# Modulation columns of layers two to four moved from TensorE steps to VectorE row sums

## The diff under test

The modulation of layers two, three and four no longer goes through TensorE. The host passes their matrices transposed, as 48 blocks a layer of 128 output features by 1,024 inputs (512 KB), and the conditions repeated on all partitions. For each block and each condition, VectorE multiplies the block by the condition's row and sums along the row into one column of `mods`; the bias is added after each 16 blocks. Blocks whose context value is not used are done for the latents alone (`n` is 1), which makes 224 passes for 144 blocks. The two block buffers and the condition rows share the room of the old step buffers. Some waits are added where the products' room is used by others.

```diff
-        for L, down0, down1 in ((0, range(0, 8, 2), range(6)), (2, (0, 4), ())):
-            if L == 2:
-                places += [(("mlstm", 1, e), self.proj[1][-1]) for e in range(1, 9)]
-                places += [(("proj", 2, e), self.proj[2][e // 2]) for e in range(4, 12)]
-            places += [(("hidden", L, f), self.gu[L, f // 2][1]) for f in range(12)]
-            places += [(("down", L, 0, f), self.down[L, 0][f]) for f in down0]
-            places += [(("hidden", L, f), self.gu[L, f // 2][1]) for f in range(12, 22)]
-            places += [(("down", L, 1, f), self.down[L, 1][f]) for f in down1]
-        assert len(places) == 4 * 3 * KD
+        assert len(places) == 3 * KD
...
+    def mod_blocks(self):
+
+        plan = [(("down", 0, 0, f), self.down[0, 0][f], 2 - f % 2) for f in range(KD)]
+        plan += [(("down", 0, 1, f), self.down[0, 1][f], 2) for f in range(KD)]
+        plan += [(("proj", 1, e), self.proj[1][e // 2], 1) for e in range(4, 24)]
+        plan += [(("hidden", 1, f), self.gu[1, f // 2][1], 1) for f in range(3, 12)]
+        plan += [(("down", 1, 0, f), self.down[1, 0][f], 1) for f in (1, 3, 5, 7)]
+        plan += [(("hidden", 1, f), self.gu[1, f // 2][1], 1) for f in range(13, 22)]
+        plan += [(("down", 1, 1, f), self.down[1, 1][f], 1) for f in (0, 2, 4)]
+        plan += [(("proj", 2, 4 + i), self.proj[2][2 + i // 2], n) for i, n in enumerate((1, 2, 1, 2, 2, 2, 2, 1))]
+        plan += [(("links", 2, g, i), self.outp[2][0] - 1, 1) for g in range(GROUPS) for i in (3, 4)]
+        plan += [(("out", 2, e), self.outp[2][e // 2], 1 + e % 2) for e in range(6)]
+        plan += [(("down", 2, 0, f), self.down[2, 0][f], 2) for f in range(KD)]
+        plan += [(("down", 2, 1, f), self.down[2, 1][f], 2) for f in range(KD)]
...
+        rest = MOD_BLOCKS * 3 - len(places)
+        for e in range(4, 8):
+            for _ in range(rest * (e - 3) // 4 - rest * (e - 4) // 4):
+                self.block_at.setdefault(("proj", 3, e), []).append(len(places))
...
+    def block(self, u):
+
+        l4, j = 1 + u // MOD_BLOCKS, u % MOD_BLOCKS
+        return l4, j, 2 if l4 == 2 or j < 16 else 1
...
+    def block(u):
+        if u >= 2:
+            sp.wait_ge(*m.block_summed.at(0, u - 2))
+        sp.dma_start(m.block_slot(u), m.A["p_modulation_rows"][u // MOD_BLOCKS, u % MOD_BLOCKS]).then_inc(m.block_in[u % 2], 16)
...
+    def modulation_block(u, place):
+
+        l4, j, n = m.block(u)
+        dve.wait_ge(m.block_in[u % 2], 16 * (u // 2 + 1))
+        if u % MOD_BLOCKS == 0 and l4 < 3:
+            dve.wait_ge(*m.condition_made.end(l4 - 1))
+        if n == 2 and u:
+            dve.wait_ge(*m.block_summed.at(0, max(0, u - 2) if m.spread(place) else u - 1))
+        for v in reversed(range(n)):
+            o = m.products(u, place) if v else m.block_slot(u)
+            i = stt(out=o, in0=m.block_slot(u), scalar=1.0, in1=m.condition_rows()[:, v, :], op0=ALU.mult, op1=ALU.mult,
+                    accum_out=m.mods[:, l4, v, j:j + 1])
+        i.then_inc(m.block_summed.sem, 1)
+        if j % 16 == 15:
+            dve.wait_ge(*m.block_summed.at(0, u))
+            y = m.mods[:, l4, 0:n, j - 15:j + 1]
+            b = cols[:, L_TAB[l4], B_MOD + j - 15:B_MOD + j + 1].unsqueeze(1).to_broadcast([P, n, 16])
+            tt(y, y, b, ALU.add).then_inc(m.biased.sem, 1)
+
     def modulate(*place):
         if place in m.mod_turn:
             bias(m.mod_turn[place])
+        for u in m.block_at.get(place, ()):
+            modulation_block(u, place)
...
     def even_normalised(n):
         t, b = (X, C)[n % 2], 4 + 2 * (n % 2)
+        dve.wait_ge(*m.block_summed.at(0, m.block_at["links", 2, n // 2, 4][-1]))
```

More of the change, by code:

```diff
@@ L85 @@
 SIDES = 2
+MOD_BLOCKS = 6 * KD
 class Signal:
@@ L203, in schedule @@
                 before = g + 6 if g >= 0 else 3
-                self.load_before.setdefault(before, []).append(s + SIDES)
+                self.load_before.setdefault(before, []).append(("step", s + SIDES))
             if s % KD == KD - 1:
                 self.mod_end[place] = s // KD
-        turns = [("proj", 0, 13), ("proj", 0, 23), ("hidden", 0, 8), ("down", 0, 0, 7), ("hidden", 0, 20), ("down", 0, 1, 6),
-                 ("mlstm", 1, 9), ("out", 2, 0), ("hidden", 2, 8), ("hidden", 2, 14), ("down", 2, 1, 0)]
@@ L209, in schedule @@
-        for third, place in enumerate(turns):
-            self.mod_turn[place] = third + 1
+        self.mod_turn = {("proj", 0, 13): 1, ("proj", 0, 23): 2}
+        self.mod_blocks()
+    def mod_blocks(self):
[11 more added lines that the diff above has]
+        plan += [(("down", 2, 1, f), self.down[2, 1][f], 2) for f in range(KD)]
+        self.block_at, places = {}, []
+        for place, g, n in plan:
+            for _ in range(n):
+                self.block_at.setdefault(place, []).append(len(places))
+                places.append(g)
+        rest = MOD_BLOCKS * 3 - len(places)
+        for e in range(4, 8):
+            for _ in range(rest * (e - 3) // 4 - rest * (e - 4) // 4):
+                self.block_at.setdefault(("proj", 3, e), []).append(len(places))
+                places.append(self.proj[3][e // 2])
+        assert len(places) == 3 * MOD_BLOCKS and rest >= 0, (len(places), rest)
+        first = self.load_before.setdefault(self.outp[0][3], [])
+        first += [("conditions", 0), ("block", 0), ("block", 1)]
+        for u, g in enumerate(places):
+            before = g + 5 if g == self.outp[2][0] - 1 else g + 6
+            if u == MOD_BLOCKS - 1:
+                self.load_before.setdefault(before, []).append(("conditions", 1))
+            if u + 2 < len(places):
+                self.load_before.setdefault(before, []).append(("block", u + 2))
@@ L348, in mod_bank, with block_slot, spread, products @@
     def mod_bank(self, third):
-        return self.bank[(4, 5, 4, 5, 4, 5, 4, 4, 4, 5, 4, 5)[third]]
+        return self.bank[(4, 5, 4)[third]]
+    def block_slot(self, u):
+        return self.side[:, 0, D * (u % 2):D * (u % 2) + D]
+    def spread(self, place):
+        return place[0] == "down" and place[1] in FAST and place[2] == 0
+    def products(self, u, place):
+        if self.spread(place):
+            return self.scr[:, D * (u % 2):D * (u % 2) + D]
+        return self.yT[:, 0:2, :].rearrange("p a n -> p (a n)")
+    def condition_rows(self):
+        return self.side[:, 1, :].rearrange("p (v k) -> p v k", v=2)
     def pair_rows(self, i):
@@ L447, in signals @@
         self.tile_done = S("weight_tile_multiplied", (0, self.item[-1].last_tile + 1))
-        self.consts, self.conditions = S("constants_set", (0, 9)), S("conditions_activated", (0, 4))
+        self.consts, self.conditions = S("constants_set", (0, 9)), S("conditions_activated", (0, 2))
         self.params_v, self.lam_exp = S("parameters_derived", (0, 9)), S("lambda_exponents", (0, 2))
-        n = 11 + PAIRS_OF_ROWS
-        self.stepped, self.mod_out, self.mod_turned = S("modulation_steps_multiplied", (0, 96)), S("modulation_rows_out", (0, n)), S(
+        n = 2 + PAIRS_OF_ROWS
+        self.stepped, self.mod_out, self.mod_turned = S("modulation_steps_multiplied", (0, 24)), S("modulation_rows_out", (0, n)), S(
             "modulation_turned", (0, n))
-        self.biased, self.gains = S("modulation_biased", (0, n)), S(
-            "norm_gains_made", (0, 2 + 2 * PAIRS_OF_ROWS), (1, 4), (2, 5), (3, 4))
+        self.biased, self.gains = S("modulation_biased", (0, 11 + PAIRS_OF_ROWS)), S(
+            "norm_gains_made", (0, 2 + 2 * PAIRS_OF_ROWS), (1, 3), (2, 5), (3, 3))
+        self.block_in = [nc.alloc_semaphore(f"modulation_block_loaded{s}") for s in range(2)]
+        self.condition_in, self.condition_made = S("condition_rows_loaded", (0, 16), (1, 16)), S("condition_rows_activated", (0, 1), (1, 1))
+        self.block_summed = S("modulation_blocks_summed", (0, 3 * MOD_BLOCKS))
         halves = [("first", half) for half in range(2)]
@@ L543, in step @@
         third, k = divmod(s, KD)
-        w = (m.A["w_mod"], m.A["mod_w_2"])[third // 6][third // 3 % 2]
+        w = m.A["w_mod"][0]
         if s >= 6:
@@ L552, in step, with condition_rows @@
         sp.dma_start(m.side[:, s % SIDES, :], w[k * P:(k + 1) * P, at:at + THIRD]).then_inc(m.side_filled[s % SIDES], 16)
+    def block(u):
+        if u >= 2:
+            sp.wait_ge(*m.block_summed.at(0, u - 2))
+        sp.dma_start(m.block_slot(u), m.A["p_modulation_rows"][u // MOD_BLOCKS, u % MOD_BLOCKS]).then_inc(m.block_in[u % 2], 16)
+    def condition_rows(blk):
+        if blk:
+            sp.wait_ge(*m.block_summed.at(0, MOD_BLOCKS - 1))
+        else:
+            sp.wait_ge(*m.stepped.end(0))
+        sp.dma_start(m.condition_rows(), m.A["p_condition_rows"][:, 2 * blk:2 * blk + 2, :]).then_inc(m.condition_in.sem, 16)
     def weights(g):
@@ L583, in sync_program @@
     for g in range(3, len(m.item)):
-        for s in m.load_before.get(g, ()):
-            step(s)
+        for kind, i in m.load_before.get(g, ()):
```

(48 more changed lines are left out.)

## The computation

```python
c_act, cc_act = jax.nn.silu(c), jax.nn.silu(c_ctx)
mod  = (c_act  @ w_mod[l] + b_mod[l])        # w_mod[l]: 1024 x 6144
modc =  cc_act @ w_mod[l] + b_mod[l]
sh1, sc1, g1, sh2, sc2, g2 = jnp.split(mod, 6, axis=-1)
x = x + g1 * mixer(rmsnorm(x, norm1_g[l]) * (1.0 + sc1) + sh1)
x = x + g2 * swiglu(rmsnorm(x, norm2_g[l]) * (1.0 + sc2) + sh2, ...)
# the same for the context with modc, where the layer still needs it
```

## The kernel as it stood

| | |
|---|---|
| time, median of three runs (lowest to highest) | 2196.87 us (2192.54 to 2202.58) |
| span of the profiled execution | 2193.0 us |
| TensorE matmul busy | 2079.4 us (95%) |
| VectorE busy | 1306.3 us (60%) |
| ScalarE busy | 1014.0 us (46%) |
| GpSimd busy | 414.4 us (19%) |
| chain that ended last, by engine | PE 78%, DVE 9%, ACT 7%, issue 3% |
| read from HBM | 306.91 MB, 140 GB/s over the span |

### Its profile

The page is one execution under the profiler, slowest core; times in us unless marked ns, Lnnn a source line. Parts: engine busy times, 40 slices in busy tenths (PEclk is TensorE's granted clock), DMA queues, the critical chain, the costliest instruction groups (busy, mean ns, idle before and its releaser), DMA issues.

```text
span 2193.0 us, 32660 instructions
## 1 busy us (share of the span) xinstructions
PE 2079.4 (95%) x13092; PEld 1694.3 (77%) x13092; DVE 1306.3 (60%) x2173; ACT 1014.0 (46%) x1811; POOL 414.4 (19%) x308
## 2 busy tenths in 40 slices
PE   6999899999999899999999999999999999978999
PEld 4666677978987776999965437798898777658999
DVE  4393657944963666655554434795497466546555
ACT  3434644523542646544553243453254356535443
POOL 1000416502521003000100241651253100000000
PEclk9999999999999999999999899999999999989999
DMA  9663023563466435456534002256344321213563
GB/s 339 222 226 115 20 78 117 181 205 131 173 215 218 132 96 192 152 161 209 171 115 173 1 1 82 92 207 197 115 174 154 120 77 58 77 39 120 170 211 116
DMA packets 271702, 310.06 MB, mean 141 GB/s; under 512 B 5568, under 2 KB 259648, under 8 KB 260288
## 3 DMA queue, kind: packets, MB, share of 16 engines
q1 hardware_dynamic: 266848, 303.33, 41.7%
q10 hardware_dynamic: 4704, 4.65, 0.7%
HBM read 306.91 MB, written 1.05 MB: 140 GB/s over the span
## 4 chain that ended last, share of the span: by engine, by line
PE 78%; DVE 9%; ACT 7%; issue 3%; DMA 1%; POOL 1%; ACTq 0%; SPq 0%; DVEq 0%; POOLq 0%
PE bank L722 78%; DVE weights_low L1507 2%; ACT weights_high L2292 1%; DVE scratch L1499 1%; PE bank L731 1%; DMA parameter_columns<-p_columns 1%; DVE big L1499 1%; DVE yT L1499 1%; DVE big L2017 0%; DVE input_low L1499 0%; ACT big L2809 0%; DVE xT L1499 0%; DMA modulation_slots<-w_mod 0%; DMA modulation_slots<-mod_w 0%; DVE token_sums L1877 0%
## 5 line engine op out<-in xcount | busy, mean ns | idle before, releaser
L722 PE MATMUL bank<-input_high,weights_high 128*128 128x256 f32 (+1 forms) x2336 | 751.6, 323 | 16.1 <-DVE weights_low L1507 6.5
L722 PE MATMUL bank<-input_high,weights_low 128*128 128x256 f32 (+1 forms) x2336 | 736.5, 317 | 0.0
L722 PE MATMUL bank<-input_low,weights_high 128*128 128x256 f32 (+1 forms) x2336 | 715.6, 317 | 5.8 <-DVE input_low L1499 5.2
L1507 DVE TENSOR_TENSOR weights_low<-weight_slots,weights_high 128x1024 fp32r<-128x1024 f32 (+2 forms) x344 | 391.5, 1177 | 205.0 <-ACT weights_high L2292 204.2
L722 PEld LDWEIGHTS bank<-input_high,weights_high 128*128 128x128 f32 x2336 | 441.3, 189 | 87.5 <-issue 37.3
L722 PEld LDWEIGHTS bank<-input_low,weights_high 128*128 128x128 f32 x2336 | 434.8, 189 | 43.2 <-DVE input_low L1499 9.9
L722 PEld LDWEIGHTS bank<-input_high,weights_low 128*128 128x128 f32 x2336 | 441.0, 189 | 33.1
L2292 ACT ACTIVATE weights_high<-weight_slots 128x1024 fp32r<-128x1024 f32 (+2 forms) x348 | 314.3, 950 | 160.8 <-PE bank L722 147.8
L1872 DVE TENSOR_TENSOR weights_low<-weight_slots,weights_high 128x512 fp32r<-128x512 f32 x216 | 231.9, 1092 | 27.8 <-ACT weights_high L2566 25.9
L722 PE MATMUL bank<-hidden_high,weights_high 128*128 128x256 f32 (+1 forms) x704 | 240.6, 342 | 0.6 <-DVE weights_low L1507 0.4
L722 PE MATMUL bank<-hidden_low,weights_high 128*128 128x256 f32 (+1 forms) x704 | 237.8, 338 | 0.0
(11 more groups left out here) (280 smaller groups left out, 2732.2 us busy)
## 6 DMA issues: line engine op xcount, KB each, us to landing
modulation_slots<-mod_w SPq DMA_DIRECT2D x48, 1024.0 KB, 7.1
modulation_slots<-w_mod SPq DMA_DIRECT2D x44, 1024.0 KB, 7.8
weight_slots<-w_gu SPq DMA_DIRECT2D x44, 1024.0 KB, 5.1
weight_slots<-ffn_w_in SPq DMA_DIRECT2D x44, 1024.0 KB, 5.1
weight_slots<-w_in SPq DMA_DIRECT2D x24, 1024.0 KB, 5.4
weight_slots<-w_down SPq DMA_DIRECT2D x16, 768.0 KB, 4.9
weight_slots<-ffn_w_out SPq DMA_DIRECT2D x16, 768.0 KB, 4.8
weight_slots<-od_w_in SPq DMA_DIRECT2D x12, 1024.0 KB, 5.0
```

The source lines that it names most:

```text
L722: return pe.matmul(o, w, r, start=start, stop=stop, skip_group_check=shared)
L1507: tt(m.w_low[:, g % 2, c], m.ring[:, g % SLOTS, c], m.w_high[:, g % 2, c].bitcast(F32), ALU.subtract).then_inc(m.low_made.sem, 1)
```

## Expected

The prediction took TensorE to set the pace where the change acts. Its terms, 78 - 18 - 6 - 9 - 8 = 37 us gained, gave 2160 us, with 2128 to 2192 us as the range.

## On the chip

The kernel needs nearly the same time, 0.47% more.

The changed kernel takes 2208.48 us, median of ten runs (2200.69 to 2212.89); the kernel before, ten runs beside it, 2198.72 us (2192.22 to 2202.67). The ratio of the two sets of runs is 1.0047, with a 95% interval of 1.0033 to 1.0060: slower by some 10 us, or 0.47%.

What follows compares the result with a forecast made beforehand.

Steps and rivals of the forecast that it cites:

- 78 us less a loss of 18 us: Whole kernel: about 72 us of steps and 6 us of turns and weight waits leave TensorE; 18 us lost in by-quarters runs.
- 23 us for the cost: VectorE's added passes: 6 us in layer two's feed-forward, 9 us in layer three's projection, some 8 us by later splits elsewhere.
- 6 in layer two's feed-forward: Layer two's feed-forward: a two-pass block adds 2.4 us of VectorE work, filling a 5.6 us tile pair; 6 us lost.
- 9 in layer three's projection: Layer three's projection: 13 two-pass blocks, 31 us, join 26.6 us of VectorE work in 64 us, two buffers; 9 us lost.
- 8 elsewhere: Second projection, attention links and last projection: later weight splits lose some 8 us.
- TensorE sets the pace where the change acts: Where the change acts: TensorE is busy in 95% of the span and makes 78% of the chain that ended last.
- half of the 36 us in the by-quarters runs would be lost: By-quarters runs, layers one and three: without 36 steps TensorE's work falls level with VectorE's; 18 of 36 us lost.
- the rest of the 78 us: Outside the by-quarters loss: what leaves TensorE in steps, turns and modulation-weight waits was counted as gained, before the passes' costs.
- The price of a pass, 1.2 us: VectorE's 224 passes over 1,024 elements: estimated at 1.2 us each from a 1,177 ns subtraction, 270 us in all.
- The way to the other side: Most of 103 block-carrying places: VectorE delays later splits a few us, eating the gain; about 2210 us, no separate chance.

## Looking back

### Why the prediction was wrong

The main cause: the 224 passes cost 51 us, because VectorE makes them ahead of the weight splits and rotary products that TensorE waits for, while the rest of the change, with 72 steps taken off TensorE, gave back only 41 us. With the passes cut to 8 of 1,024 elements, and everything else of the change in place, the kernel took 2157.05 us against 2194.57 us for the kernel before beside it (ratio 0.9814); with them whole it is 0.47% slower than the kernel before. The prediction had 78 us less a loss of 18 us, 60 us, for the gain and 23 us for the cost. Both terms failed, the cost by 28 us and the gain by 19 us, and together they are the 47 us between 37 us faster and 10 us slower.

- That the passes would cost 23 us in waits (6 in layer two's feed-forward, 9 in layer three's projection, 8 elsewhere) is the term that was sized worst: they cost 51 us. Layer two's feed-forward was 15 us longer with whole passes than with short ones (212.5 against 197.5 us); TensorE's waits for weight splits there were 13.8 us against 2.3 us. Layer three's projection was sized rightly: it cost 10.7 us (by the times of the same matmuls in the two traces), at its end, where VectorE's rotary products stand behind the last blocks; the attention links behind it cost 2.6 us. Where the prediction had 8 us, some 25 us are left: the starts of the second by-quarters runs, whose first splits stand behind the last blocks of the down tiles, 3 and 2 us, layer two's projection and mLSTM 2 to 5 us, layer four's projection and mixer 6 to 9 us (in two profiles each), and several stages 1 to 3 us each. Small differences of stages are not more than that: a stage with nothing changed in it differs by 2 to 6 us between profiles.
- That TensorE sets the pace where the change acts was the first step of the prediction, and it was too coarse. It held in the down tiles and in layer three's projection, where steps that were cut came back. In the by-quarters runs TensorE was full only because its steps filled it: a pair of weight items took 21.8 us with two steps in it and 21.5 us without, since VectorE is busy for 20.3 of these 21.5 us.
- That half of the 36 us in the by-quarters runs would be lost named the right limit, VectorE, and was too small a loss. With the 44 steps of the two by-quarters feed-forwards, some 40 us of TensorE, cut to a sliver in the kernel before, it gained 11 us. VectorE's busy time there had been read as work that can be moved closer together; a third of it is waiting for GpSimd, which cannot. With GpSimd's weight sums cut short, VectorE's busy time in a first run fell from 66.1 of 70.0 to 44.4 of 64.4 us, a pair without steps from 21.5 to 19.6 us, and the change became 29 us faster, the kernel before only 6 us.
- That the rest of the 78 us (72 us of steps and 6 us of turns and waits, for which the prediction shows no row) would return whole failed for the mLSTM too: its 8 steps filled idle time. The 28 steps outside the by-quarters feed-forwards gave back 18 us when cut. That makes 29 us for all 72 steps; where the other 12 of the 41 us come from (the columns' turns, the 1 MB loads) was not tried apart.
- The price of a pass, 1.2 us, was right for one alone: the median is 1219 ns. In part that was luck, since the 1,177 ns it was taken from is a mean over three widths of tile; the tiles of 1,024 columns by themselves took 1303 ns in the mean. That a pass can meet GpSimd was left out. 33 of the 224 passes, which began while an instruction of GpSimd was running, took 1.6 to 3.4 us, 39 us more together. The timeline of the kernel after in the links shows it (start us, us, engine), VectorE's passes and below GpSimd's sum:

```profile
1267.40 1.23 DVE L1599 SCALAR_TENSOR_TENSOR yT<-modulation_slots 128x1024 f32<-128x1024 f32 x1
1268.55 3.38 DVE L1599 SCALAR_TENSOR_TENSOR modulation_slots<-modulation_slots 128x1024 f32<-128x1024 f32 x1
...
1268.00 2.85 POOL L726 TENSOR_TENSOR yT<-yT,big 128x1024 f32<-128x1024 f32 x1 [3.60 <-ACT big L2820]
```

The second pass is 2.16 us longer than one alone, about as long as GpSimd's sum runs beside it. The Trainium skill, page "SBUF — State Buffer", section "Who interferes with whom", says that a VectorE instruction with two SBUF inputs contends with a GpSimd instruction that reads SBUF, and that the port pair they share is an exclusive lock. The trace agrees, here and in the splits of 0.68 us that take 1.78 us beside a sum. Eight passes in the links were lengthened so, 17 us together, but the kernel lost only 2.6 us there.

- The way to the other side that the prediction named, blocks that hold up later weight splits until the gain is eaten, is what happened, to the time that it gave (about 2210 us against 2208.48); it was given too little weight. That the time agrees so closely is in part luck: it sets a larger cost against a larger gain than the 51 and 41 us measured. And the cost is not spread over most of the 103 places but sits in a few stages.

Loads were not the cause: with short passes every block was still loaded, and TensorE was busy for 79.00 of 79.00 us in layer two's feed-forward. VectorE waited for blocks for 5.8 us in all. TensorE's granted clock was lower with the change (means of 0.971 to 0.978 over its ten runs, 0.981 to 0.988 before) and back at 0.981 to 0.986 with short passes, so it is a part of what the passes cost: at the end of layer three's projection, where TensorE waits, the clock was 0.73 against 1.00 with short passes. Behind the first add of layer one's mixer the same 11,119 matmuls were busy for 1765.5 us in the change's profile and for 1744.9 us with short passes; some 21 us of the cost are thus slower matmuls, an estimate from one profile each, and the rest waits. 6.8 us of the profiled span come from a low stretch in layer one's mLSTM, ahead of all passes, and are no part of the change. How much of the 51 us is the passes' own time and how much their 39 us beside GpSimd was not tried apart, and stays open.

### What to carry to other kernels

Work taken off a full engine returns only in stages where no other engine is within a few per cent of the same length; look at the period of one repeated unit of work, before and after (here 21.8 and 21.5 us for a pair that lost 2 us of TensorE's work), not at the busy share of the engine that is full. Work given to an engine that is idle for 40% in the mean is paid for where that engine, in order, feeds the full one, so price it stage by stage, ahead of the splits or products that the next tile needs. Count VectorE and GpSimd as one resource where both read two operands from SBUF: part of what reads as VectorE's busy time is waiting for the other, and it does not compress.

### What was not expected of the hardware

VectorE's subtraction of two 128x512 operands took 0.68 us alone and up to 1.78 us beside a GpSimd sum of 1.62 us; over 216 such splits the mean was 1084 ns with GpSimd's sums whole and 699 ns with them short, as these groups of the change and of its variant with short sums show.

```profile
L1958 DVE TENSOR_TENSOR weights_low<-weight_slots,weights_high 128x512 fp32r<-128x512 f32 x216 | 230.1, 1084 | 27.0 <-ACT weights_high L2657 25.2
```

```profile
L1959 DVE TENSOR_TENSOR weights_low<-weight_slots,weights_high 128x512 fp32r<-128x512 f32 x216 | 150.3, 699 | 84.5 <-ACT weights_high L2658 84.5
```

The granted clock of one stage differed between executions without a cause in that stage's instructions. Layer two's projection and mLSTM, in which the change takes out 8 steps, in windows of the kernel before, the kernel after, and the kernel after with GpSimd's sums short, whose instructions in this stage are those of the kernel after (length, busy us of TensorE, its weight loads, VectorE, ScalarE and GpSimd, granted clock):

```profile
714.20:886.30 172.10, 156.51 (x1008) 129.98 (x1009) 108.84 (x259) 99.66 (x193) 21.69 (x31) 0.98 0.42 137
```

```profile
702.60:878.80 176.20, 153.36 (x936) 133.16 (x937) 132.66 (x304) 98.97 (x192) 21.68 (x31) 0.93 0.49 162
```

```profile
682.60:856.30 173.70, 147.16 (x936) 127.07 (x937) 132.77 (x305) 98.81 (x192) 21.64 (x31) 0.98 0.50 164
```

The mean over the stage is 0.98 before and 0.93 after, a higher share of stretches at 1.2 GHz and a lower one at 2.4 GHz. But with the same steps gone and the same whole passes the third has 0.98 again, so neither the steps nor the passes are shown to lower the clock here; a stage's clock has to be compared over several executions.
